# Two-block transformer forward: each HGRN step's last projection issued behind its diagonal sum

**Profile.** The page is one execution under the profiler, slowest core; times in us unless marked ns, Lnnn a source line. Parts: engine busy times, 40 slices in busy tenths (PEclk is TensorE's granted clock), DMA queues, the critical chain, the costliest instruction groups (busy, mean ns, idle before and its releaser), DMA issues.

```text
span 2526.0 us, 30661 instructions
## 1 busy us (share of the span) xinstructions
PE 2382.1 (94%) x12338; PEld 1940.8 (77%) x12338; DVE 1392.1 (55%) x2101; ACT 1167.2 (46%) x1928; POOL 33.7 (1%) x50
## 2 busy tenths in 40 slices
PE   7999998999999999989999899999899999988998
PEld 6888566778878885667788788786688788756886
DVE  5653864366565538643565665434565566434655
ACT  5453433355555435443554554314554454444553
POOL 0001000000000010000000000000000000000000
PEclk9999999999999999999999999979999999989999
DMA  7672322266656624223566466331466566404563
GB/s 225 182 228 92 134 101 100 100 182 186 199 153 198 210 96 153 84 86 132 156 186 198 147 189 196 116 123 67 125 200 194 156 194 184 159 34 125 178 197 109
DMA packets 446117, 383.59 MB, mean 152 GB/s; under 512 B 12557, under 2 KB 376090, under 8 KB 445850
## 3 DMA queue, kind: packets, MB, share of 16 engines
q1 hardware_dynamic: 445706, 380.58, 48.6%
q10 hardware_dynamic: 272, 1.05, 0.1%
HBM read 380.54 MB, written 1.05 MB: 151 GB/s over the span
## 4 chain that ended last, share of the span: by engine, by line
PE 51%; DVE 4%; ACT 2%; issue 0%; POOL 0%; DMA 0%; ACTq 0%; SPq 0%
PE psum L445 16%; PE psum L468 11%; PE psum L450 8%; PE psum L709 3%; PE psum L717 3%; PE psum L571 2%; PE psum L678 1%; PE psum L1284 1%; PE psum L631 1%; PE psum L700 1%; DVE arena_r L407 1%; DVE hat L282 1%; DVE ring_r L556 1%; PE psum L298 0%; PE psum L1415 0%
## 5 line engine op out<-in xcount | busy, mean ns | idle before, releaser
L445 PE MATMUL psum<-arena_r 128*128 128x512 f32 x2816 | 710.2, 394 | 4.4 <-ACT arena_r L402 4.4
L445 PEld LDWEIGHTS psum<-arena_r 128*128 128x128 f32 x2816 | 522.3, 190 | 107.5 <-DVE arena_r L313 6.6
L468 PE MATMUL psum<-arena_r 128*128 128x512 f32 x2112 | 513.0, 392 | 6.5 <-DVE arena_r L517 6.5
L468 PEld LDWEIGHTS psum<-arena_r 128*128 128x128 f32 x2112 | 385.2, 188 | 82.5 <-issue 9.7
L407 DVE TENSOR_TENSOR arena_r<-gu_w,arena_r 128x1024 fp32r<-128x1024 f32 x352 | 429.1, 1221 | 7.6 <-ACT arena_r L402 7.6
L450 PEld LDWEIGHTS psum<-arena_r 128*128 128x128 f32 x2816 | 385.0, 191 | 27.5
L485 ACT ACTIVATE arena<-psum 128x512 f32<-128x512 f32 x176 | 105.1, 597 | 626.9 <-PE psum L450 626.9
L510 DVE TENSOR_TENSOR arena<-psum,arena 128x512 f32<-128x512 f32 x176 | 121.6, 691 | 494.2 <-ACT arena L485 493.9
L450 PE MATMUL psum<-arena_r 128*128 128x256 f32 x2816 | 393.4, 283 | 0.0
L402 ACT ACTIVATE arena_r<-gu_w 128x1024 fp32r<-128x1024 f32 x352 | 368.6, 1050 | 0.0
L418 DVE TENSOR_TENSOR arena_r<-dn_w,arena_r 128x1024 fp32r<-128x1024 f32 x176 | 214.4, 1218 | 3.5 <-ACT arena_r L413 3.5
(11 more groups left out here) (278 smaller groups left out, 2114.7 us busy)
## 6 DMA issues: line engine op xcount, KB each, us to landing
gu_w<-in_ffn_w_gate SPq DMA_DIRECT2D x176, 512.0 KB, 4.0
gu_w<-in_ffn_w_up SPq DMA_DIRECT2D x176, 512.0 KB, 5.4
dn_w<-in_ffn_w_down SPq DMA_DIRECT2D x176, 512.0 KB, 5.9
ring<-in_w_in SPq DMA_DIRECT2D x14, 2048.0 KB, 8.3
ring<-in_ev_w_in SPq DMA_DIRECT2D x5, 2048.0 KB, 7.9
ring<-in_cross_wk SPq DMA_DIRECT2D x4, 2048.0 KB, 9.5
ring<-in_cross_wv SPq DMA_DIRECT2D x4, 2048.0 KB, 7.9
ring<-in_w_out SPq DMA_DIRECT2D x4, 2048.0 KB, 9.0
```

The costliest lines, as they stand in the source:

```text
L445: PE.matmul(psum[:, g, :], gu_hi_t[:, s, j, k * P:(k + 1) * P], flat(hT_parts[:, k, :, :]), start=(k == 0), stop=False, skip_group_check=True)
L468: t = PE.matmul(psum[:, ACC[2 * i + half], :], l[:, s, i * P:(i + 1) * P], r[:, s, half * 512:(half + 1) * 512], start=(b == 0 and p == 0) ...
```

**Starting point.**

- time, median of 3 runs: 2526.05 us (2522.79 to 2529.78)
- profiled execution, own time: 2527.29 us
- its span: 2526.0 us
- TensorE matmul busy: 2382.1 us (94%)
- VectorE busy: 1392.1 us (55%)
- ScalarE busy: 1167.2 us (46%)
- mean granted TensorE clock: 0.97

**Computes.**

```python
def hgrn2_chunk_scan(q, k, v, logf):
    ...
    gc = jnp.cumsum(to_chunks(logf), axis=-2)
    def step(state, inp):
        q_, k_, v_, g_ = inp
        o_inter = jnp.einsum('bhtk,bhkv->bhtv', q_ * jnp.exp(g_), state)
        diff = g_[:, :, :, None, :] - g_[:, :, None, :, :]
        decay = jnp.exp(jnp.where(mask, diff, -jnp.inf))
        a = jnp.einsum('bhtk,bhsk,bhtsk->bhts', q_, k_, decay)
        o = o_inter + jnp.einsum('bhts,bhsv->bhtv', a, v_)
        ...
def hybrid_mixer(h, w_in, lb, out_norm_w, fox_bf, w_out):
    z = h @ w_in
    hq, hf, hi, hg, fq, fk, fv, ff = jnp.split(z, offsets, axis=-1)
    ...
    o_f = forgetting_attention(heads(fq, FOX_HEADS), heads(fk, FOX_HEADS), ...)
    ...
    return o @ w_out
def memory_cross_attention(h, m, wq, wk, wv, wo):
    ...
    k = (m @ wk).reshape(B, M, CROSS_HEADS, CROSS_DH)
```

**Modification.** In each step all jobs but the last are issued ahead of the diagonal sum, and the last one is issued behind it. The step with one job (mk7) has it behind its sum. The order of the linear scores and sums at the end of each step, and the programs of the other engines, stay as they are.

```diff
         cycle[0] = 4
         for step in range(len(SPREAD) + 1):
+            jobs = jobs_at[step] if step < len(SPREAD) else []
+            for part, j in jobs[:-1]:
+                pe_job(PE, l, part, j)
             if step < len(SPREAD):
-                for part, j in jobs_at[step]:
-                    pe_job(PE, l, part, j)
                 pe_diagonal_sums(PE, l, step)
+            for part, j in jobs[-1:]:
+                pe_job(PE, l, part, j)
             if step % 2 == 0 and step > 0:
                 pe_linear_scores(PE, l, step // 2 - 1)
             if step % 2 == 1 and step > 2:
```

**Estimate beforehand.** Two nearly balanced loops, TensorE's own work and the round trip through VectorE, were taken to bound the eight steps. Waits of 16 us and dips of 6 to 9 made 22 us per layer, twice 44: 2526 + 44 = 2570 us, range 2553 to 2584.

**Effect.** Slower: a run takes 2.0% more time than it did.

With the change the kernel takes 2575.98 us (median of 5, 2571.08 to 2578.12) against 2526.05 us before: a ratio of 1.0199, 95% interval 1.0185 to 1.0213, so about 50 us slower. The profiled execution has a span of 2574.6 us, 48.6 us more than before. It has the same number of instructions. TensorE's busy time rose by 16 us, VectorE's by 0.2 us, and the mean granted clock fell from 0.97 to 0.96.

What follows compares the result with a forecast made beforehand.

Steps and rivals of the forecast that it cites:

- The first sum: Step 0: the sum, moved ahead of the second value projection, idles TensorE for 5.7 us until the query product ends.
- The even steps: Sums 3 and 5: one projection delays the linear scores, the other alone covers VectorE's 7.3 us; about 3.7 us idle each.
- The last sum: Sum 7: no projection left in front, VectorE's 5 us lie bare, last scores delayed; about 3 us per layer.
- the wait behind the forget gate: In front of sum 6: the existing wait of 3.42 us was predicted to stay.
- The clock: Low granted clock after waits: two or three further dips on the path, 6 to 9 us per layer.
- The case for a faster kernel: Earlier sums free VectorE sooner; both 3.42 us waits and their 3.4 us dips go, giving 2512 us; faster 0.02.
- the round trip: Eight steps: the loop from a diagonal sum through VectorE to the next; its length speaks against a faster kernel.

Runs made afterwards that it cites:

- the kernel with fillers: The whole change plus unused identity-times-ones matmuls in front of sums 0, 3, 5, 6 and 7, against the kernel before: 2557.84 us, ratio 1.0123.

**Why the prediction was right.**

**The main cause.** The change makes TensorE wait in front of diagonal sums. A sum that comes one projection earlier stops the engine until VectorE has its operand ready, while the projection that could have filled the time stands behind it. Between the first query product and the first FoX score of layer 0, the waits of diagonal sums for VectorE rose from 4.2 us in 3 waits to 21.3 us in 5 waits. TensorE issues its matmuls in a fixed order, and the trace shows it idle for 5.74 us in front of the first sum with a projection next in line that, in the kernel before, ran there without a wait. The Trainium skill, PSUM — Partial Sum Buffer, "Engine vs sequencer instructions", says that matmuls start and complete in program order. The trace agrees. The low clock that follows such waits makes up the rest, about a third of the growth in layer 0 and a quarter in layer 1. The two layers' stretches grew by 44.8 us of the 48.6 us between the profiled spans.

**The first sum: right.** It was foreseen that the sum of step 0, moved ahead of the second value projection, would idle TensorE for 5.7 us until the query product ends. It waits 5.74 us. With only this step changed the kernel took 2541.27 us, 14.6 us more than before, for that wait and slow matmuls behind it, in both layers.

**The even steps: right.** VectorE needs 7.3 us from the end of the linear scores to the next query product, and two projections (7.17 us) just covered that. With one of the two standing in front of the scores, 3.7 us of idle time were expected in front of sums 3 and 5; 3.82 and 3.92 us were measured. With the scores issued in front of the held-back projection these waits shrank to 0.37 and 0.27 us, the one in front of the last sum from 5.27 to 1.62 us, and the kernel took 2546.55 us instead of 2575.98. The split itself costs next to nothing there; the place of the scores does.

**The last sum: the kind right, the size off.** For the wait that opens when the last sum has no projection left in front of it, net of what is won behind it, the prediction set 3 us. The wait grew from 0.38 to 5.27 us, which is 4.9 us. The projection (3.6 us) only changed sides of the sum: what it adds behind is what it no longer takes in front, so it cancels and the wait stands whole. With this step changed alone the two layers grew by 5.5 and 4.2 us. Two small terms were left out and offset this: a wait of 1.05 us in front of the first memory-key projection went away, very likely because the load of its weights had more time (11.4 us from its issue instead of 7.9), and the wait behind the forget gate fell from 3.42 to 2.54 us. In sum 5.7 + 3.5 + 3.9 + 4.9 - 1.05 - 0.9 = 16.1 us per layer, against the 16 of the prediction. That the total agreed is in part two errors that cancelled.

**The clock: the mechanism right and shown apart, its size partly by luck.** The prediction put 6 to 9 us per layer on two or three further dips of the granted clock. Layer 0 grew by 23.6 us, of which 16.1 us are waits, which leaves 7.5 us; in layer 1 it is 21.2 - 16.1 = 5.1 us, less than predicted. The count and the price were both off and cancelled: layer 0 has four new dips, behind sums 0, 3, 5 and 7, but they cost 1.6 to 2.8 us each and not 3.4 (start to start, against the same entries in the kernel with fillers), and the dip behind the forget gate's wait, taken as unchanged, shrank from about 3.0 to 1.6 us. In the changed kernel the waits of 3.8 us and more were followed by matmuls that ran at up to 1.8 times their length (a sum of 1.06 us at 1.93 us), with a mean granted clock of 0.77 over the 10.4 us behind the first wait and 0.87 over layer 0's stretch. With useless matmuls put into the waits the clock stayed at 1.00, every sum took 1.06 to 1.07 us and the kernel took 2557.84 us, 18 us less, though it did more. So both the wait and the dip are real costs, and the dip follows from the idle engine. A shorter wait need not bring one: behind the 1.62 us in the kernel with the scores first, the sum took 1.06 us. The Trainium skill, TensorE: Matmul & The Clock Gate, Part 1, "What's actually happening", says that a gate sets the array's clock by how busy the engine has been, and lists two states, 1.2 and 2.4 GHz. The trace agrees: the entries behind a wait are lengthened by a factor that stays under 2, the ratio of those levels (1.8 for a sum, 1.93 against 1.06 us).

**The case for a faster kernel: rightly given little weight.** The prediction's strongest argument against itself was that earlier sums free VectorE sooner and so remove the wait of 3.42 us in each layer. It was held unlikely because of the length of the round trip. The round trip is a closed loop, in which VectorE is released by the sum, and the next sum by VectorE. Moving the sum earlier shifts the loop once; it does not shorten it. And in the even steps VectorE is held by the additions behind the linear scores, whose wait rose from 3.68 to 7.33 us in step 2 of layer 0. VectorE did not run ahead: in layer 0 its waits for the linear scores rose from 13.4 to 26.2 us in all. The wait of 3.42 us fell by 0.9 us and did not go.

**The predicted time**, 2570 us, lies 6 us under the measured 2576. The waits and dips account for 44.8 us, as predicted (44). The other 3.8 us of the profiled spans lie outside the changed stretches; the last section shows one stretch there that is 4.7 us longer by its clock alone. Why the medians differ by 49.9 us and not by 45 is not settled.

**What to carry to other kernels.**

When an in-order engine alternates between work on another engine's loop and work that is free to stand anywhere, put the free work between the release of the other engine and the point where its answer is needed, and compare lengths. Here 7.17 us of projections stood against a round trip of 7.3 us, and taking one projection out of the gap opened 3.8 us of idle time. Find the release that really starts the other engine: in the even steps it was not the sum, but the linear scores behind it. An idle TensorE costs more than its idle time; count the slow matmuls that follow it, here 1.6 to 2.5 us for a wait of 5.4 to 5.8 us in front of the first sum.

**What the runs showed of the hardware that was not expected.**

The low clock also comes and goes in code that two kernels share, at waits of the same length, and this moves the time by microseconds. The latent-attention stage of the second block is the same program in both kernels. Up to its last third the two traces run within 0.2 us of each other. Then the same entries follow the same waits at different speeds. Before, timeline of TensorE:

```profile
2282.77 1.58 PE L678 MATMUL psum<-arena 128*128 128x128 f32 x12 [0.75 <-DVE arena L669]
...
2288.30 1.58 PE L678 MATMUL psum<-arena 128*128 128x128 f32 x12 [1.05 <-DVE arena L669]
```

After:

```profile
2326.45 2.51 PE L678 MATMUL psum<-arena 128*128 128x128 f32 x12 [0.75 <-DVE arena L669]
...
2333.59 2.80 PE L678 MATMUL psum<-arena 128*128 128x128 f32 x12 [1.05 <-DVE arena L669]
```

And the stretch from there to the output projection, before and after (the seventh figure is the granted clock):

```profile
2282.80:2302.90 20.10, 14.06 (x101) 10.94 (x102) 8.86 (x29) 11.21 (x30) 0.00 (x0) 0.92 0.64 187
```

```profile
2326.60:2351.40 24.80, 18.75 (x101) 14.30 (x102) 8.86 (x29) 11.09 (x29) 0.00 (x0) 0.72 0.51 148
```

The same 101 matmuls were busy for 14.06 us at a clock of 0.92 and for 18.75 us at 0.72, and this one stretch is 4.7 us longer. Of the other four profiled kernels, the three with the scores first, only step 0 changed and only step 7 changed have the first of these entries slow (2.49 to 2.52 us), the one with fillers has it fast (1.57 us). Whether that is chance of the single execution or fixed by where the stretch falls in time was not tried. Over the six profiled kernels the time outside the changed stretches ranged from 2368.8 to 2376.5 us, so differences of less than about 8 us between two spans mean little unless they are read stretch by stretch. The kernel that issues the linear scores in front of the held-back projection had the 2376.5 us, which is why its time stood 20 us above that of before while its changed stretches account for 13.7.
